# First receptance slot between the second lora products, receptance copied to SBUF by ScalarE, scans of all pairs first

**Trace summary.** One profiled execution on the slowest core, in us unless ns is written; L12 is line 12 of the kernel. 1 busy time (PEld: TensorE's weight loads), 2 busy tenths in 40 slices (PEclk: granted clock), 3 DMA queues, 4 the chain that ended last, 5 costly groups with the idle time before them and its releaser, 6 DMA issues.

```text
span 1449.3 us, 28475 instructions
## 1 busy us (share of the span) xinstructions
PE 1376.6 (95%) x11734; PEld 1341.0 (93%) x11734; DVE 859.5 (59%) x1297; ACT 584.6 (40%) x757; POOL 16.5 (1%) x30
## 2 busy tenths in 40 slices
PE   5999999697699998999999999999999999999997
PEld 5999999586689995899999999999999999999996
DVE  5555544776879376755555555555546766555443
ACT  6333333476344332453333343333333235334332
POOL 0000000300000000000000000000000000000000
PEclk9999999898899899999999999999999999999998
DMA  6444344232125211244433444343444434444342
GB/s 226 145 145 145 118 139 150 88 118 87 59 71 170 76 48 55 88 146 145 145 136 127 153 165 145 145 147 134 142 158 147 149 142 147 147 155 155 123 141 98
DMA packets 44220, 188.98 MB, mean 130 GB/s; under 512 B 15888, under 2 KB 17296, under 8 KB 28016
## 3 DMA queue, kind: packets, MB, share of 16 engines
q1 hardware_dynamic: 44144, 187.89, 37.6%
HBM read 182.65 MB, written 5.22 MB: 130 GB/s over the span
## 4 chain that ended last, share of the span: by engine, by line
PE 89%; DVE 4%; ACT 4%; issue 2%; POOL 1%; DMA 0%; DVEq 0%; ACTq 0%; SPq 0%
PE psum L338 49%; PE psum L370 22%; PE psum L817 4%; PE psum L508 4%; ACT w_hi L247 1%; PE psum L1003 1%; PE psum L978 1%; PE psum L1052 1%; PE psum L903 1%; PE psum L1072 1%; PE psum L889 1%; PE psum L1036 1%; PE psum L1021 1%; PE psum L1085 1%; PE psum L843 1%
## 5 line engine op out<-in xcount | busy, mean ns | idle before, releaser
L252 DVE TENSOR_TENSOR w_lo<-w_raw,w_hi 128x2048 fp32r<-128x2048 f32 (+1 forms) x188 | 388.3, 2065 | 234.5 <-ACT w_hi L247 234.2
L338 PE MATMUL psum<-x_hi,w_hi 128*128 128x322 f32 (+2 forms) x1600 | 499.2, 312 | 16.9 <-DVE w_lo L252 16.9
L247 ACT ACTIVATE w_hi<-w_raw 128x2048 fp32r<-128x2048 f32 (+1 forms) x188 | 326.0, 1734 | 449.7 <-PE psum L338 227.2
L338 PE MATMUL psum<-x_hi,w_lo 128*128 128x322 f32 (+2 forms) x1600 | 500.3, 313 | 0.0
L338 PE MATMUL psum<-x_lo,w_hi 128*128 128x322 f32 (+2 forms) x1600 | 500.2, 313 | 0.0
L338 PEld LDWEIGHTS psum<-x_hi,w_hi 128*128 128x128 f32 x1600 | 303.6, 190 | 18.6 <-DVE w_lo L252 18.5
L338 PEld LDWEIGHTS psum<-x_hi,w_lo 128*128 128x128 f32 x1600 | 302.4, 189 | 0.0
L338 PEld LDWEIGHTS psum<-x_lo,w_hi 128*128 128x128 f32 x1600 | 301.5, 188 | 0.2
L370 PE MATMUL psum<-h_hi,w_lo 128*128 128x322 f32 (+2 forms) x704 | 219.8, 312 | 0.0
L370 PE MATMUL psum<-h_lo,w_hi 128*128 128x322 f32 (+2 forms) x704 | 219.2, 311 | 0.0
L370 PE MATMUL psum<-h_hi,w_hi 128*128 128x322 f32 (+2 forms) x704 | 218.8, 311 | 0.0
(11 more groups left out here) (210 smaller groups left out, 1350.9 us busy)
## 6 DMA issues: line engine op xcount, KB each, us to landing
w_raw<-in_gu SPq DMA_DIRECT2D x88, 1024.0 KB, 4.8
w_raw<-in_down SPq DMA_DIRECT2D x64, 704.0 KB, 4.1
w_raw<-in_mix SPq DMA_DIRECT2D x16, 1024.0 KB, 4.8
w_raw<-in_scin SPq DMA_DIRECT2D x12, 1024.0 KB, 4.8
w_raw<-in_wo SPq DMA_DIRECT2D x4, 1024.0 KB, 4.9
w_raw<-in_scout SPq DMA_DIRECT2D x4, 1024.0 KB, 4.8
s<-in_wkv SPq DMA_DIRECT2D x8, 256.0 KB, 3.5
out_wkvs<-s SPq DMA_DIRECT2D x8, 256.0 KB, 2.0
```

Of the source, the lines that this page charges most:

```text
L247: act.activation(whi[par][:, :tiles * P], raw[par][:, :tiles * P], ACT.Copy).then_inc(hi_ready, 1)
L252: dve.tensor_tensor(wlo[par][:, :n], raw[par][:, :n], whi[par][:, :n].bitcast(F32), ALU.subtract).then_inc(lo_ready, 1)
L338: last = pe.matmul(PS[:, banks[j], :n], w[:, (2 * k + j) * P:(2 * k + j + 1) * P], v[:, k, :n], start=(k == 0 and i == 0), stop=(k == KT - ...
```

**Old kernel.**

| | before |
|---|---|
| median of 3 runs | 1453.37 us (1451.28 to 1453.46) |
| the profiled execution | 1451.06 us |
| its span | 1449.3 us |
| TensorE busy | 1376.6 us (95%) |
| VectorE busy | 859.5 us (59%) |
| ScalarE busy | 584.6 us (40%) |
| GpSimd busy | 16.5 us (1%) |
| chain that ended last: TensorE, VectorE, ScalarE | 89%, 4%, 4% |

**Reference program.**

```python
def _rwkv7_time_mix(h, wkv0, shift0, mu, w_rkv, w0, w1, w2, a0, a1, a2, g1, g2,
                    k_k, k_a, r_k, ln_w, ln_b, w_o):
    bsz, t_len, _ = h.shape
    f32 = jnp.float32
    prev = jnp.concatenate([shift0[:, None, :].astype(h.dtype), h[:, :-1]], axis=1)
    xx = prev - h
    xr, xw, xk, xv, xa, xg = [h + xx * mu[c] for c in range(6)]
    r = xr @ w_rkv[0]
    k = xk @ w_rkv[1]
    v = xv @ w_rkv[2]
    w = -jax.nn.softplus(-(w0 + jnp.tanh(xw @ w1) @ w2)) - 0.5
    decay = jnp.exp(-jnp.exp(w.astype(f32)))
    a = jax.nn.sigmoid(a0 + (xa @ a1) @ a2)
    g = jax.nn.sigmoid(xg @ g1) @ g2
    kk = (k * k_k).astype(f32).reshape(bsz, t_len, N_HEADS, HEAD_DIM)
    kk = kk / jnp.maximum(jnp.linalg.norm(kk, axis=-1, keepdims=True), 1e-12)
    k = k * (1.0 + (a - 1.0) * k_a)

    def heads(z):
        return z.astype(f32).reshape(bsz, t_len, N_HEADS, HEAD_DIM)

    r_h, k_h, v_h, a_h, d_h = heads(r), heads(k), heads(v), heads(a), heads(decay)
    b_h = kk * a_h

    def step(S, inp):
        r_t, d_t, k_t, v_t, kk_t, b_t = inp
        S = (S * d_t[..., None, :]
             + jnp.einsum('bhij,bhj->bhi', S, -kk_t)[..., None] * b_t[..., None, :]
             + v_t[..., :, None] * k_t[..., None, :])
        return S, jnp.einsum('bhij,bhj->bhi', S, r_t)

    tm = lambda z: jnp.swapaxes(z, 0, 1)
    S_fin, ys = lax.scan(step, wkv0.astype(f32),
                         (tm(r_h), tm(d_h), tm(k_h), tm(v_h), tm(kk), tm(b_h)))
    y = tm(ys)
    mean = jnp.mean(y, axis=-1, keepdims=True)
    var = jnp.mean(jnp.square(y - mean), axis=-1, keepdims=True)
    yn = ((y - mean) * lax.rsqrt(var + GN_EPS)).reshape(bsz, t_len, D_MODEL)
    yn = yn * ln_w.astype(f32) + ln_b.astype(f32)
    bonus = jnp.sum(r_h * k_h * r_k.astype(f32), axis=-1, keepdims=True) * v_h
    o = ((yn + bonus.reshape(bsz, t_len, D_MODEL)) * g.astype(f32)).astype(h.dtype)
    return o @ w_o, S_fin.astype(wkv0.dtype), h[:, -1].astype(shift0.dtype)
...
for i in range(DEPTH):
    x = x + 0.5 * _swiglu(_rmsnorm(x, ffn_norm[i, 0]), w_gu[i, 0], w_down[i, 0])
    x = x + mixer(_rmsnorm(x, mix_norm[i]))       # i = 0: _rwkv7_time_mix, i = 1: short convolution
    x = x + 0.5 * _swiglu(_rmsnorm(x, ffn_norm[i, 1]), w_gu[i, 1], w_down[i, 1])
x = _rmsnorm(x, final_norm)
```

**Change tried.** Six things are done together. The outer weights of the decay's lora (the second half of slot 4) go to a buffer of their own, `w_out`, so that slot 4's buffer is free after the inner product and slot 6 is split into it earlier. The first receptance slot is multiplied tile by tile between the loras' outer products (`receptance`, `out_w`). ScalarE copies the receptance from PSUM to `ar`, and VectorE then scales it there. The eight scans of the log decays come first, in a loop of their own (`pair_logs`). GpSimd computes the factors that ScalarE computed. Masks of the couplings, products of receptance and key, and the turning follow pair by pair between the scalings of the later pairs. Banks, buffers and the constants of the waits are renumbered to fit. The diff, cut to its core:

```diff
--- before.py
+++ after.py
...
@@ -141,6 +141,7 @@
...
         sw = at("sw", [P, PAIRS, TS], start=o3)
+        w_out = at("w_out", [P, KT, 2, P], F32R, start=o3 + 4 * (2 * TS + 64))
...
@@ -614,19 +618,19 @@
...
-        LAST_GROUP = [0, 1, 2, 3, 9, 13, 14, 15, 16, 17, 18, 19, 20, 21, 22, 26]
+        LAST_GROUP = [0, 1, 2, 3, 4, 13, 14, 15, 16, 17, 18, 19, 20, 21, 22, 26]
         MIX_ORDER = [0, 1, 2, 3, 4, 5, 7, 8, 9, 10, 6, 11, 12, 13, 14, 15]
         XK, XW, XA, XR, XG, XV = 1, 2, 3, 4, 5, 6
         SPLIT_ROWS = {26: 13, 20: 14, 14: 15}
...
+        BANKS.update({R_GROUP + i: b for i, b in enumerate((4, 0, 2, 4))})
         BANKS.update({G_GROUP: 2})
         BANKS.update({V_GROUP + i: b for i, b in enumerate((0, 2, 0, 2))})
...
-
...
+        Z_BANKS = (6, 4)
+
+        MIXED = {XK: (4, 5, 4, 5), XV: (2, 3, 4, 5)}
...
@@ -844,6 +849,36 @@
...
 
+            def out_w(m):
+
+                b = open_group()
+                for i, (part, v) in enumerate(((0, thi), (0, tlo), (1, thi))):
+                    for j in range(2):
+                        last = pe.matmul(PS[:, b + j, :T], w_out[:, m + j, part, :], v[:, 0, :], start=(i == 0), stop=(i == 2))
+                last.then_inc(mix_out, 1)
+
+            def receptance(slot, b, tiles):
+
+                for k in tiles:
+                    if slot == 6:
+                        pe.wait_ge(xlo_ready, 8 * XR + k + 1)
+                    for j in range(2):
+                        for i, (w, v) in enumerate(passes(whi[slot % 2], wlo[slot % 2], xhi, xlo)):
+                            last = pe.matmul(PS[:, b + j, :T], w[:, (2 * k + j) * P:(2 * k + j + 1) * P], v[:, k, :],
+                                             start=(k == 0 and i == 0), stop=(k == KT - 1 and i == 2))
+                    if slot == 9 and k < KT - 1:
+                        last.then_inc(x_used, 1)
+                    if k == KT - 1:
+                        last.then_inc(mix_out, 1)
+
+            def spread(p):
+
+                pe.wait_ge(kk_inv, 1)
+                if p >= 2:
+                    pe.wait_ge(a_normed, p - 1)
+                pe.matmul(PS[:, 6 + p % 2, :T], con[:, K_SELT + P * p:K_SELT + P * p + P], rstd[:, :],
+                          start=True, stop=True).then_inc(kk_spread, 1)
...
@@ -853,36 +888,53 @@
...
             lora_inner(5, XA)
+
             pe.wait_ge(lora_lo, 1)
-            lora_out(4, KT, (0,))
+            out_w(0)
+            out_w(2)
+            pe_slot_wait(pe, MIXB + 6)
+            receptance(6, BANKS[R_GROUP], (0, 1))
+            out_w(4)
+            receptance(6, BANKS[R_GROUP], (2,))
+            out_w(6)
+            receptance(6, BANKS[R_GROUP], (3,))
             pe.wait_ge(lora_lo, 2)
-            lora_out(5, KT, (1,), PAD)
-
-            def spread(p):
-
-                if p >= 2:
-                    pe.wait_ge(a_normed, p - 1)
-                pe.matmul(PS[:, 4 + p % 2, :T], con[:, K_SELT + P * p:K_SELT + P * p + P], rstd[:, :],
-                          start=True, stop=True).then_inc(kk_spread, 1)
-
-            pe.wait_ge(kk_inv, 1)
-            for s in range(4):
-                spread(2 * s)
-                spread(2 * s + 1)
-                project(6 + s, XR, s == 0, s == 3)
+            lora_out(5, KT, (1,), PAD, (0, 2))
+            receptance(6, BANKS[R_GROUP], (4,))
+            lora_out(5, KT, (1,), PAD, (2, 4))
+            receptance(6, BANKS[R_GROUP], (5,))
+            lora_out(5, KT, (1,), PAD, (4, 6))
+            receptance(6, BANKS[R_GROUP], (6,))
+            lora_out(5, KT, (1,), PAD, (6, 8))
+            spread(0)
+            spread(1)
+            receptance(6, open_group(), (7,))
+
+            pe_slot_wait(pe, MIXB + 7)
+            b = open_group()
+            for k in range(0, KT, 2):
+                receptance(7, b, (k, k + 1))
+                spread(2 + k // 2)
+            pe_slot_wait(pe, MIXB + 8)
+            b = open_group()
+            for k in range(0, KT, 2):
+                receptance(8, b, (k, k + 1))
+                if k < 4:
+                    spread(6 + k // 2)
+            pe_slot_wait(pe, MIXB + 9)
+            receptance(9, open_group(), range(KT))
...
@@ -1128,6 +1182,13 @@
...
 
+                if k == 4:
+                    act.wait_ge(raw_full[0], 16 * (MIXB // 2 + 2) + 16)
+                    act.wait_ge(mix_out, LAST_GROUP[2] + 1)
+                    act.activation(whi[0][:, :KT * P], raw[0][:, :KT * P], ACT.Copy)
+                    act.activation(w_out[:, :, 0, :], raw[0][:, KT * P:].rearrange("p (m c) -> p m c", c=P),
+                                   ACT.Copy).then_inc(hi_ready, 1)
+                    return
                 split_act(act, (MIXB + k) // 2, k % 2, BIG, mix_out, LAST_GROUP[k - 2] + 1)
 
...
@@ -1209,46 +1281,60 @@
...
-            x_hi_tile(XR, 0)
-            x_hi_tile(XR, 1)
+            split(6)
+            for k in range(KT - 1):
+                x_hi_tile(XR, k)
             act.wait_ge(mix_out, 6)
             act.activation(tmp[1][:, :T], PS[:, 2, :T], ACT.Copy).then_inc(mix_evac, 1)
             act.wait_ge(mix_evac, 6)
             act.activation(thi[:, 1, :], tmp[1][:, :T], ACT.Copy).then_inc(lora_hi, 1)
+            x_hi_tile(XR, KT - 1)
+            act.wait_ge(kk_max, 1)
+            act.activation(tmp[3][0:HEADS, :T], tmp[3][0:HEADS, :T], ACT.Sqrt).then_inc(kk_root, 1)
             for s in range(4):
-                x_hi_tile(XR, 2 + s)
-                evac(6 + s, [(sw[:, m, PAD:], ACT.Sigmoid, vec[:, m, V_W0:V_W0 + 1], False) for m in (2 * s, 2 * s + 1)])
-            split(6)
-            x_hi_tile(XR, KT - 2)
-            x_hi_tile(XR, KT - 1)
-            for s in range(4):
-                evac(10 + s, [(bk[:, m, :, 0, :], ACT.Sigmoid, vec[:, m, V_A0:V_A0 + 1], True) for m in (2 * s, 2 * s + 1)])
-                factors(s)
-                if s == 1:
-                    act.wait_ge(kk_max, 1)
-                    act.activation(tmp[3][0:HEADS, :T], tmp[3][0:HEADS, :T], ACT.Sqrt).then_inc(kk_root, 1)
+                take_w(s)
+            for s in range(3):
+                take_a(s)
             split(7)
-            for p in range(PAIRS):
-                if p in (2, 4, 6):
-                    split(7 + p // 2)
-                decay(p)
-                if p >= 1:
-                    decay_r(p - 1)
+            take_a(3)
+            take_r(0)
+            split(8)
+            decay(0)
+            decay(1)
+            act.wait_ge(logs_ready, PAIRS)
             for lo, hi, first, step in ((0, PCHUNKS, C - 1, C), (PCHUNKS, PCHUNKS + SEQS, PCHUNKS * C + STEPS - 1, STEPS)):
                 act.activation(dend[:, :, lo:hi], sw[:, :, first:first + (hi - lo - 1) * step + 1:step], ACT.Exp,
                                scale=-E_HALF).then_inc(ends_ready, 1)
-            decay_r(PAIRS - 1)
+            decay_r(0)
+            decay_r(1)
+            take_r(1)
+            split(9)
+            decay(2)
+            decay(3)
+            take_r(2)
+            split(10)
+            decay(4)
+            decay(5)
+            take_r(3)
+            decay_r(2)
+            decay_r(3)
+            decay(6)
             x_hi_tile(XG, 0)
             x_hi_tile(XG, 1)
+            decay_r(4)
+            take_bk(0)
+            decay(7)
+            decay_r(5)
+            x_hi_tile(XG, 2)
+            take_bk(1)
+            decay_r(6)
+            x_hi_tile(XG, 3)
+            take_bk(2)
+            decay_r(7)
             split(11)
-            for p in range(PAIRS):
-                if p >= 2:
-                    x_hi_tile(XG, p)
-                act.wait_ge(bk_turned, p + 1)
-                act.wait_ge(rk_ready, p + 1)
-                act.activation(bk[:, p, 0:8].rearrange("p c h t -> p (c h t)"), PS[:, 2, :], ACT.Copy)
-                act.activation(bk[:, p, 8:].rearrange("p c h t -> p (c h t)"), PS[:, 3, :(CHUNKS - 8) * HD], ACT.Copy)\
-                    .then_inc(kv_turned, 1)
+            for p in range(3, PAIRS):
+                x_hi_tile(XG, p + 1) if p + 1 < KT else None
+                take_bk(p)
             act.wait_ge(rk_sum, PAIRS)
             act.wait_ge(rk_zeroed, 1)
...
@@ -1344,6 +1430,12 @@
                 pool.wait_ge(xx_all, k + 1)
                 pool.tensor_tensor(xx[:, k, seqs], shin[:, SEQS * k:SEQS * k + SEQS], hc[:, k, seqs],
                                    ALU.subtract).then_inc(xx_ready, 1)
+            pool.wait_ge(xlo_ready, 8 * XA + KT)
+            for m in range(PAIRS):
+                pool.wait_ge(mix_evac, 11 + m // 2)
+                pool.tensor_scalar(fac[:, m, :].rearrange("p (c t) -> p c t", t=C), bk[:, m, :, 0, :],
+                                   vec[:, m, V_KA:V_KA + 1], vec[:, m, V_OMKA:V_OMKA + 1], ALU.mult,
+                                   ALU.add).then_inc(fac_ready, 1)
             pool.wait_ge(z_ready, 2 * PAIRS)
             for j in range(2):
```

(181 more changed lines are left out.)

52 lines of the change are left out of this document (27 added, 25 removed).

**Effect.** The kernel now needs 1.7% less time.

| | before | after |
|---|---|---|
| median | 1452.32 us (1450.84 to 1453.46) | 1428.30 us (1427.63 to 1429.77) |
| ratio | | 0.9832, 95% interval 0.9819 to 0.9845 |
| span of the profiled execution | 1449.3 us | 1426.7 us |
| gate's inner product starts (timeline) | 422.59 us | 398.66 us |
| first couplings on TensorE | 385.33 us | 371.51 us |

What follows compares the result with a forecast made beforehand. No engine was taken as full before the gate product; two in-order queues wait for each other. Gains of 10 and 5 us less 2 give 13 us, hence 1440 us, range 1430 to 1451.

Steps and rivals of the forecast that it cites:

- That no engine was full, and that time before the gate's inner product counts nearly one for one: From the inner lora products' end to the gate product, two in-order queues wait; bringing that product forward shortens the program.
- About 10 of the 12.0 us that VectorE waits for high weight halves go: On six splits VectorE waits 12.0 us for ScalarE's high weight halves; about 10 us of it was expected to go.
- The reason given: ScalarE makes the high weight halves late because evictions and 5.0 us of factors stand before them.
- 5 us for the scans and the first receptance slot together: Eight scans (6.8 us) and the first receptance slot fill a stretch where VectorE idled 12.4 of 25 us; gain 5 us.
- Nothing charged for copying the receptance on ScalarE: Copying the receptance to SBUF adds ScalarE work, but ScalarE was busy only 19.20 of 51 us; cost put at nothing.
- 2 us lost at the loras: Receptance mixtures between the last low halves delay the second inner product about 2 us; the first lora product follows split 6.
- the sum: Net gain before the gate product: 10 us of waits plus 5 us for scans and slot, less 2 us, gives 13 us.
- the forecast of 13 us: The predicted net gain of the whole change, 10 + 5 - 2 = 13 us, for a time of 1440 us.
- The strongest way to lose: ScalarE's fixed queue order makes each pair wait on three engines; 1 us on eight pairs plus a late split gives 1456 us.

**Why the prediction was right in direction and too small.**

Main cause: the new order of the work on VectorE and ScalarE. With the queues' old order put back and every buffer, bank, copy and moved factor of the change kept, the kernel took 1450.76 us, against 1428.30 with the change and 1452.82 before: the order carries about 22 of the 24 us. Up to 3.7 of these 22 may belong to where the copies of the receptance stand in ScalarE's queue in that run: VectorE waits 10.4 us for high weight halves inside the pairs there, against 6.7 in the kernel before, which has no such copies. Put back in steps, it costs 9.7 us (8.3 by the ratios) for masks, products and turning behind all scalings (1438.03 us), 4.3 us more for the scans inside the pairs (1442.31 us), and 8.5 us more for the rest, the fronts of the pairs and the splits in their old places (1450.76 us). That rest was not taken apart; in the traces both parts of it show, the first couplings at 384.74 instead of 375.22 us, and VectorE's waits for high halves inside the pairs (splits 8 to 11) at 10.4 instead of 2.0 us.

- *That no engine was full, and that time before the gate's inner product counts nearly one for one*: right. That product starts 23.9 us earlier (422.59 to 398.66) in two profiled runs whose spans differ by 22.6 us; the median fell by 24.0 us. In the 102.56 us before it TensorE had idled 23.1 us and VectorE 28.8; now, in 78.56 us, it is 6.1 and 10.6 us.
- *About 10 of the 12.0 us that VectorE waits for high weight halves go*: half of it came. Over six splits the wait is now 6.8 us, so 5.2 went. Inside the pairs nearly all of it went, from 6.7 to 1.3 us; the wait ahead of the pairs stayed, 5.33 before and 5.50 after. What kept that one is the first receptance slot between the outer products: with that slot behind them it is 0.36 us and all six waits 1.6 us, so that 10.4 of the 12.0 would have gone (though VectorE then waits 3.99 us for TensorE). The reason given, evictions and factors ahead of the halves, fits only the wait ahead of the pairs; inside them the half stood behind a decay that itself waits for VectorE (1.40 us ahead of the second split inside the pairs, in the row below). The factors were not the cause of what is left, since with them back on ScalarE the kernel took 1428.01 us; in the old order that was not run.
- *5 us for the scans and the first receptance slot together*: the scans give that nearly alone. Put back into the pairs they cost 4.0 us (1432.33 us, with so wide a scatter that the times alone don't show it; the gate product starts 4.9 us later) and 4.3 us on top of the masks. The first receptance slot between the outer products costs time: multiplied behind them, the kernel took 1424.98 us, 3.3 us less, since the outer products then end earlier and the next slot's split starts 5.1 us earlier. So this half of the term had the wrong sign.
- *Nothing charged for copying the receptance on ScalarE, 2 us lost at the loras*: neither was tested by itself. A loss at the loras is seen, but hardly at the second inner product, which starts at 316.12 instead of 316.10 us and ends 0.5 us later: the first outer product starts at 323.39 instead of 319.90, as TensorE waits 2.9 us for the low half of the first lora's hidden values (the row below), which stands behind the early split on VectorE.
- *The step that failed*: the sum took only VectorE's waits off the path and put the last stretch, 26.66 us in which TensorE's couplings set the pace, at its old length. The prediction named the masks and couplings only as a way to lose. In fact they are where the new order gains most: with them between the scalings, TensorE is busy 26.91 of the 27.16 us from the first coupling to the gate product; with them last, it idles 8.80 us before the third pair and needs 37.85 us for the same work. That term, put at nothing, measured 9.7 us, nearly the 11 us by which the forecast of 13 us fell short of 24. With the masks last the kernel gains 14.3 us, near the 13, but partly by luck: of the terms in the 13, the wait for high halves gave half and the first receptance slot cost time, while 8.5 us came from the order of the pairs' fronts and the splits.
- *The strongest way to lose, a round trip through three engines for each pair*: it did not come. TensorE, at 3.38 us a pair, sets the pace there, and ScalarE is busy 16.28 of 27.16 us.

ScalarE before, a high half behind a decay; the group of the first lora's outer products after, 316 to 405 us; and the windows of the couplings, after and with the masks last:

```profile
362.85 0.48 ACT L1191 ACTIVATE tmp<-sw 128x336 f32<-128x336 f32 x1 [1.40 <-DVE ar L1417]
363.24 1.90 ACT L247 ACTIVATE w_hi<-w_raw 128x2048 fp32r<-128x2048 f32 x1
```

```profile
L857 PE MATMUL psum<-t_hi,w_out 128*128 128x336 f32 x16 | 4.6, 389 | 2.9 <-DVE t_lo L1513 2.9
```

```profile
371.50:398.66 27.16, 26.91 (x722) 22.08 (x721) 25.14 (x54) 16.28 (x37) 2.26 (x2) 1.00 0.25 58
```

```profile
371.70:409.55 37.85, 28.80 (x722) 23.87 (x721) 29.37 (x60) 16.17 (x37) 2.44 (x2) 0.86 0.22 52
```

The same 722 matmuls take 28.80 instead of 26.91 us with the masks last: besides the gap, TensorE runs at a lower mean granted clock (0.86 instead of 1.00). The Trainium skill ("Perfetto Trace Analysis", section "Optimization Strategy") says that where the most contended engine changes over time, interleaving those regimes may help in addition to work inside each one. The traces agree: before, VectorE was the busier engine from 345 to 396 us (44.01 us against TensorE's 38.42) and TensorE behind it (24.64 us of 26.66 against 17.28); after, from the first coupling to the gate product, TensorE is busy 26.91 and VectorE 25.14 of 27.16 us.

**What to carry to other kernels.**

When VectorE sets the pace of one stretch and TensorE that of the next, with the same items going through both, the second stretch is itself a term of the sum: ask whether the items can flow through one by one, and which banks or buffers have to be free for that. In an in-order queue, a piece that a far stage needs (here the high half of the next weight slot) should not stand behind one that waits for the engine it will feed, unless that engine has other work until then: in the kernel after a high half also stands behind a copy that waits 5.88 us for TensorE, and VectorE, which has pairs' work to do, loses 0.51 us. This place of the splits was not run by itself. Filling idle time of TensorE with a product that others do not yet need can delay the release of a buffer that they do: here the slot between the outer products cost 3.3 us.

**What the runs showed of the hardware.**

- TensorE's couplings of one pair, 44 matmuls of 64 x 64, took 2.61 us right after 8.80 us of idle time, at a granted clock of 0.50 (1.2 GHz; window 384.56 to 387.17 with the masks last), and 1.45 us in a stretch with a granted clock of 1.00 (2.4 GHz): a factor of 1.8. So this gap on TensorE cost more than its own length.
- A factor of 128 x 352 took GpSimd 946 ns and ScalarE 673 ns, and with the new order the kernel's time did not depend on which did it (1428.30 and 1428.01 us).
- A change of ScalarE's function table took 1.28 us, with the next activation 0.01 us behind it. The Trainium skill ("ScalarE: Activation LUTs", section "What ACT_TABLE_LOAD costs") gives about 1283 ns for the load and about 1380 ns more for a drain; the load agrees, and no drain shows here. Timeline of ScalarE after, where the activation ahead of the load ended at 322.43 + 0.47 = 322.90 us:

```profile
322.43 0.47 ACT L1201 ACTIVATE x_hi<-mixed_w 128x336 fp32r<-128x336 f32 x1
322.91 1.28 ACT L1293 ACT_TABLE_LOAD   x1
324.20 0.48 ACT L1293 ACTIVATE tmp<-tmp 16x336 f32<-16x336 f32 x1
```
